# Attention bias in a decoder trunk: layout by key and head, or by head, and what of it is fetched

## What was changed

The small tensor in memory becomes one row per head (32 rows of 27 + 128 + 27 floats, the outer ones the mask value), stored by one transfer of 32 rows. A tile is laid out query x head x key. Both tiles are filled once with the mask value by GpSimd, and each group then fetches only the band: three transfers, each of 28 queries x 8 heads x 155 floats (a run of 620 bytes). The table product on TensorE is turned round (heads on partitions), so that the GpSimd reversal of `onehot` and the two fills of memory go. VectorE's bias operand is read with a step of one float instead of eight.

```diff
-    bias_rows_dram = nc.dram_tensor("bias_rows_dram", [NKV, BIAS_ROW, GROUP], F32)
+    BIAS_PARTS = 3
+    PART = WIN // BIAS_PARTS
+    PAD = PART - 1
+    BAND_ROW = PAD + WINDOW + PAD
+    bias_dram = nc.dram_tensor("bias_dram", [NH, BAND_ROW], F32)
...
-    bias = [place(f"bias{i}", [P, KEYS, GROUP]) for i in range(BIAS_SLOTS)]
+    bias = [place(f"bias{i}", [P, GROUP, KEYS]) for i in range(BIAS_SLOTS)]
...
             def load_bias(g):
                 if g == 0:
-                    sp.wait_ge(bias_stored, 48)
-                    sp.wait_ge(x_folded, 2)
-                elif g == 1:
-                    sp.wait_ge(ssq_done, 1)
+                    sp.wait_ge(bias_stored, 16)
+                if g < BIAS_SLOTS:
+                    sp.wait_ge(bias_masked, g + 1)
                 else:
                     sp.wait_ge(biased, 2 * (g - BIAS_SLOTS + 1))
-                src = bass.AP(tensor=bias_rows_dram, offset=(g * BIAS_ROW + 1) * GROUP, ap=[[GROUP, WIN], [1, KEYS * GROUP]])
-                sp.dma_start(bias[g % BIAS_SLOTS][0:WIN].rearrange("p k h -> p (k h)"), src).then_inc(bias_landed[g % BIAS_SLOTS], 16)
+                for first in range(0, WIN, PART):
+                    band = bias[g % BIAS_SLOTS][first:first + PART, :, KEYS - WINDOW - first - PART:KEYS - 1 - first]
+                    src = bass.AP(tensor=bias_dram, offset=g * GROUP * BAND_ROW, ap=[[1, PART], [BAND_ROW, GROUP], [1, PAD + WINDOW]])
+                    sp.dma_start(band, src).then_inc(bias_landed[g % BIAS_SLOTS], 16)
...
-            pool.wait_ge(bias_filled, 1)
-            for first in (0, KEYS):
-                pool.dma_start(bias_rows_dram.ap()[:, first:first + WIN, :].rearrange("g r h -> g (r h)"), bias_fill[0:NKV, :]).then_inc(bias_stored, 16)
-            pool.wait_ge(table_landed, 32)
-            nc.gpsimd.tensor_copy(onehot_back[0:NB, :], onehot[0:NB, ::-1]).then_inc(onehot_turned, 1)
...
             pool.wait_ge(bias_built, 1)
-            pool.dma_start(bias_rows_dram.ap()[:, WIN:KEYS, :].rearrange("g r h -> r g h"),
-                           bias_rows[:].rearrange("p (g h) -> p g h", g=NKV)).then_inc(bias_stored, 16)
+            pool.dma_start(bias_dram.ap(), bias_by_head[0:NH, :]).then_inc(bias_stored, 16)
+            pool.wait_ge(x_folded, 2)
+            nc.gpsimd.memset(bias[0][0:WIN], MASKED).then_inc(bias_masked, 1)
...
             def mask_bias(g):
-                rows = bias[g % BIAS_SLOTS][0:WIN, BAND:KEYS, :]
-                nc.gpsimd.tensor_tensor(rows, rows, key_mask[0:WIN, KEYS - BAND - 1::-1].unsqueeze(2).broadcast_to([WIN, KEYS - BAND, GROUP]),
+                rows = bias[g % BIAS_SLOTS][0:WIN, :, BAND:KEYS]
+                nc.gpsimd.tensor_tensor(rows, rows, key_mask[0:WIN, KEYS - BAND - 1::-1].unsqueeze(1).broadcast_to([WIN, GROUP, KEYS - BAND]),
                                         ALU.add).then_inc(bias_ready, 1)
+            pool.wait_ge(ssq_done, 1)
+            nc.gpsimd.memset(bias[1][0:WIN], MASKED).then_inc(bias_masked, 1)
...
-                                                              bias[old % BIAS_SLOTS][0:WIN, ::-1, 4 * half + j], 1.0, sink[0:WIN, heads.start + j:heads.start + j + 1],
+                                                              bias[old % BIAS_SLOTS][0:WIN, 4 * half + j, ::-1], 1.0, sink[0:WIN, heads.start + j:heads.start + j + 1],
...
-            pe.wait_ge(onehot_turned, 1)
-            nc.tensor.matmul(ps[:, 7, 0:NH], onehot_back[0:NB, :], table[0:NB, :], start=True, stop=True).then_inc(table_multiplied, 1)
+            pe.wait_ge(table_landed, 32)
+            nc.tensor.matmul(ps[0:NH, 7, 0:WINDOW], table[0:NB, :], onehot[0:NB, :], start=True, stop=True).then_inc(table_multiplied, 1)
```

More of the change, by code:

```diff
@@ L69, in build_trunk @@
     FG = FC // UNIT_K
-    BIAS_ROW = WIN + KEYS
     T_MLP = [WIN - FROM_ATTN, WIN - FROM_POOL]
@@ L224, in build_trunk @@
     place_at[0] = max(place_at[0], sq_end)
-    bias_rows = place("bias_rows", [P, NH])
     key_mask = place("key_mask", [P, KEYS])
@@ L230, in build_trunk @@
     k_t_at = place_at[0]
-    bias_fill = place("bias_fill", [P, WIN * GROUP])
-    onehot_back = place("onehot_back", [P, WINDOW])
-    assert WIN * GROUP + WINDOW <= NKV * KEYS
+    bias_by_head = place("bias_by_head", [P, BAND_ROW])
     place_at[0] = k_t_at
@@ L287, in build_trunk @@
         squared, ssq_done, rstd_ready = sem("squared"), sem("ssq_done"), sem("rstd_ready")
-        table_multiplied, bias_filled, bias_built, bias_stored = sem("table_multiplied"), sem("bias_filled"), sem("bias_built"), sem("bias_stored")
-        onehot_turned = sem("onehot_turned")
+        table_multiplied, bias_built, bias_stored = sem("table_multiplied"), sem("bias_built"), sem("bias_stored")
+        head_ssq_filled, bias_masked = sem("head_ssq_filled"), sem("bias_masked")
+        bias_padded = sem("bias_padded")
         bias_landed, bias_ready = [sem(f"bias_landed{i}") for i in range(BIAS_SLOTS)], sem("bias_ready")
@@ L421, in mask_bias @@
             def mask_bias(g):
-                pool.wait_ge(bias_landed[g % BIAS_SLOTS], 16 * (g // BIAS_SLOTS + 1))
-                rows = bias[g % BIAS_SLOTS][0:WIN, BAND:KEYS, :]
-                nc.gpsimd.tensor_tensor(rows, rows, key_mask[0:WIN, KEYS - BAND - 1::-1].unsqueeze(2).broadcast_to([WIN, KEYS - BAND, GROUP]),
+                pool.wait_ge(bias_landed[g % BIAS_SLOTS], 16 * BIAS_PARTS * (g // BIAS_SLOTS + 1))
+                rows = bias[g % BIAS_SLOTS][0:WIN, :, BAND:KEYS]
+                nc.gpsimd.tensor_tensor(rows, rows, key_mask[0:WIN, KEYS - BAND - 1::-1].unsqueeze(1).broadcast_to([WIN, GROUP, KEYS - BAND]),
                                         ALU.add).then_inc(bias_ready, 1)
+            pool.wait_ge(ssq_done, 1)
+            nc.gpsimd.memset(bias[1][0:WIN], MASKED).then_inc(bias_masked, 1)
             pool.wait_ge(kv_summed, 2)
@@ L559, in attend @@
                     act.wait_ge(k_turned, 1)
-                    act.wait_ge(bias_stored, 48)
+                    act.wait_ge(bias_stored, 16)
                     nc.scalar.activation(k_t[:, :, 0:OLD], ps[:, 2, :].rearrange("p (h q) -> p h q", h=NKV), ACT.Identity, scale=k_gain)
@@ L722, in first_h_lo @@
                                         ALU.subtract).then_inc(h_ready, 1)
-            nc.vector.memset(bias_fill[0:NKV, :], MASKED)
-            nc.vector.memset(head_ssq[:], 1.0).then_inc(bias_filled, 1)
+            nc.vector.memset(bias_by_head[0:NH, :], MASKED).then_inc(bias_padded, 1)
+            nc.vector.memset(head_ssq[:], 1.0).then_inc(head_ssq_filled, 1)
             dve.wait_ge(cols_landed, 16)
@@ L731, in _ @@
             dve.wait_ge(table_multiplied, 1)
-            nc.vector.tensor_copy(bias_rows[:], ps[:, 7, 0:NH]).then_inc(bias_built, 1)
+            dve.wait_ge(bias_padded, 1)
+            nc.vector.tensor_copy(bias_by_head[0:NH, PAD:PAD + WINDOW], ps[0:NH, 7, WINDOW - 1::-1]).then_inc(bias_built, 1)
             split_lo(U_KV + KV_ORDER.index(1))
@@ L749, in finish_kv @@
             def finish_kv(u):
-                dve.wait_ge(bias_filled, 1)
+                dve.wait_ge(head_ssq_filled, 1)
                 for b, rows in enumerate((OLD, WIN)):
```

## The program it belongs to

```python
bias = rel_bias[:, _t5_band_buckets()].astype(jnp.float32)     # distance n = BLOCK + i - j
bias = bias.reshape(N_KV_HEADS, GQA_GROUP, BLOCK, 2 * BLOCK)
mask = jnp.asarray(_band_mask(nb))[None, :, None, None]        # 0 <= distance < 128, key position >= 0
s = jnp.where(mask, s + bias, NEG_INF)
sink = sinks.astype(jnp.float32).reshape(N_KV_HEADS, GQA_GROUP)[:, :, None, None]
m = jnp.maximum(jnp.max(s, axis=-1, keepdims=True), sink)
p = jnp.exp(s - m)
p = p / (jnp.sum(p, axis=-1, keepdims=True) + jnp.exp(sink - m))
```

## Baseline

| what | value |
|---|---|
| time, median of 3 (lowest to highest) | 924.56 us (922.93 to 925.95) |
| profiled execution: span of the slowest core | 924.0 us; cores 911.5 to 924.0 us |
| granted TensorE clock, mean | 0.987 to 0.994 of full speed on every core |
| PE busy | 890.1 us (96%) |
| VectorE (DVE) / ScalarE (ACT) / GpSimd (POOL) busy | 689.7 / 589.5 / 95.9 us |
| DMA | 42952 packets, 301.36 MB, mean 326 GB/s; queue q1 97.9% of 16 engines |
| chain of waits that ended last | PE 50%, DMA 37%, DVE 6%, ACT 3% |
| bias added to scores, one head (L787, DVE) | x32, median 608 ns |
| key mask added to a bias tile (L425, POOL) | x4, 2244 to 6393 ns |
| weight unit, issue to landing | median 9.4 us |

### Its profile

How to read it: one execution, slowest core, us unless ns; L and a number is a source line. 1 busy time by engine, 2 the same in 40 slices (tenths; PEclk the granted TensorE clock), 3 DMA queues, 4 the chain that set the end, 5 groups by cost and what they waited for, 6 DMA issues and landing times.

```text
span 924.0 us, 10139 instructions; the slowest of 8 cores (911.5 to 924.0 us)
## 1 busy us (share of the span) xinstructions
PE 890.1 (96%) x3722; PEld 526.1 (57%) x3722; DVE 689.7 (75%) x834; ACT 589.5 (64%) x671; POOL 95.9 (10%) x154
## 2 busy tenths in 40 slices
PE   8988989999999999999999999899999999999897
PEld 5645656655556656656656556655555555544445
DVE  2868998867787787787787877568777877767766
ACT  2656677676666666676665767456666765656665
POOL 3351520610000000000000004420000000000000
PEclk9998999999999999999999999899999999999999
DMA  8999999999999999999999999999999999999995
GB/s 256 318 310 325 319 331 327 323 328 336 334 334 337 334 338 332 332 337 334 340 326 340 328 336 334 336 338 335 333 335 337 337 333 332 333 335 326 334 336 181
DMA packets 42952, 301.36 MB, mean 326 GB/s; under 512 B 5115, under 2 KB 5431, under 8 KB 6936
## 3 DMA queue, kind: packets, MB, share of 16 engines
q1 hardware_dynamic: 42440, 300.04, 97.9%
q0 software_dynamic: 464, 0.69, 0.3%
HBM read 300.41 MB, written 0.30 MB: 325 GB/s over the span
## 4 chain that ended last, share of the span: by engine, by line
PE 50%; DMA 37%; DVE 6%; ACT 3%; issue 2%; POOL 1%; SPq 0%; POOLq 0%; ACTq 0%
DMA raw<-in_w_units 29%; PE ps L964 12%; PE ps L965 12%; PE ps L963 12%; PE ps L953 10%; DMA raw<-in_w_last 8%; ACT w_hi L484 2%; DVE w_lo L689 2%; DVE probs L787 1%; PE ps L1151 1%; PE ps L1080 1%; DVE probs L803 1%; PE ps L1082 1%; POOL token_rstd L319 0%; PE ps L1204 0%
## 5 line engine op out<-in xcount | busy, mean ns | idle before, releaser
L689 DVE TENSOR_TENSOR w_lo<-raw,w_hi 128x2048 fp32r<-128x2048 f32 x227 | 519.5, 2300 | 124.2 <-ACT w_hi L484 121.8
L484 ACT CAST w_hi<-raw 128x2048 fp32r<-128x2048 f32 x227 | 430.2, 1904 | 130.2 <-DMA raw<-in_w_units 88.1
L963 PE MATMUL ps<-w_hi,h_win 128*84 128x512 f32 (+2 forms) x596 | 248.2, 416 | 8.1 <-DVE w_lo L689 8.0
L964 PE MATMUL ps<-w_lo,h_win 128*84 128x512 f32 (+2 forms) x596 | 235.8, 396 | 0.0
L965 PE MATMUL ps<-w_hi,h_win 128*84 128x512 f32 (+2 forms) x596 | 235.3, 395 | 0.0
L953 PE MATMUL ps<-raw,h_whole 128*84 128x512 f32 (+2 forms) x400 | 179.9, 592 | 0.0
L963 PEld LDWEIGHTS ps<-w_hi,h_win 128*84 128x84 f32 (+2 forms) x596 | 86.9, 146 | 67.7 <-DVE w_lo L689 14.8
L964 PEld LDWEIGHTS ps<-w_lo,h_win 128*84 128x84 f32 (+2 forms) x596 | 86.6, 145 | 51.6 <-issue 7.9
L965 PEld LDWEIGHTS ps<-w_hi,h_win 128*84 128x84 f32 (+2 forms) x596 | 86.5, 145 | 51.6 <-issue 0.6
L953 PEld LDWEIGHTS ps<-raw,h_whole 128*84 128x84 f32 (+2 forms) x400 | 58.0, 146 | 92.9 <-issue 84.8
L963 PE MATMUL ps<-w_hi,g_hl 128*82 128x512 f32 x176 | 73.6, 418 | 3.4 <-DVE w_lo L689 3.3
(11 more groups left out here) (157 smaller groups left out, 666.9 us busy)
## 6 DMA issues: line engine op xcount, KB each, us to landing
raw<-in_w_units SPq DMA_DIRECT2D x260, 1024.0 KB, 9.4
raw<-in_w_last SPq DMA_DIRECT2D x21, 1024.0 KB, 9.3
bias<-bias_rows_dram SPq DMA_DIRECT2D x4, 556.5 KB
x_all<-in_x SPq DMA_DIRECT2D x4, 424.0 KB, 13.2
raw<-in_w_last SPq DMA_DIRECT2D x4, 256.0 KB, 7.9
taps<-in_taps POOLq DMA_DIRECT2D x1, 352.0 KB, 8.0
out<-x_half SPq DMA_DIRECT2D x2, 128.0 KB, 1.8
pool_maps<-in_pool_maps POOLq DMA_DIRECT2D x1, 84.6 KB, 7.9
```

Of the source, the lines that this page charges most:

```text
L484: nc.scalar.copy(w_hi[:, s % HI_SLOTS], raw[u % LO_SLOTS][:]).then_inc(hi_split, 1)
L689: nc.vector.tensor_tensor(w_lo[u % LO_SLOTS][:], raw[u % LO_SLOTS][:], w_hi[:, s % HI_SLOTS].bitcast(F32), ALU.subtract).then_inc(lo_split, 1)
L963: nc.tensor.matmul(o, hi, w_hi[:, hi_at, k, :], start=(first and k == 0), stop=False)
L964: nc.tensor.matmul(o, hi, w_lo[lo_at][:, k, :], start=False, stop=False)
```

## A guess before measuring

DMA time was taken as the bound: 1.9 us less for bytes, at most 0.5 us less for store and fills, up to 4.4 us more for runs; between -2.4 and +2.5, likeliest about +1 us, so 925.5 us, range 921 to 931.

## Timing with the edit

Change in run time: -0.26%.

| | before | after |
|---|---|---|
| time, median | 924.62 us (22 runs) | 922.93 us (22 runs) |
| ratio | | 0.9974, 95% interval 0.9965 to 0.9983 |
| in us of before | | -2.4 us, -3.2 to -1.6 |
| profiled execution, slowest core | 924.0 us | 920.5 us |

The kernel is faster by 0.26%, a small gain clear of its interval. The chip has a slower state that lengthens some executions, so all ratios here are estimated from the others alone, and differ a little from the quotient of the medians shown (here 0.9982, or 1.7 us). The time predicted was 925.5 us, a change within noise but upwards; the measured median lies in the range of 921 to 931 us, but it moved the other way.

A forecast was written before the change was run, and what follows sets the result against it.

The forecast's parts named there:

- What bounds the kernel: Whole kernel: DMA engines bound it, packets filling 98.9% of 16 engines from 20 to 120 us; issuing queue waits 1.9 us for TensorE.
- The bytes: Bias fetches in the weight stream: 2.28 MB (7.1 us) replaced by 1.67 MB (5.2 us) at 320 GB/s, 1.9 us less.
- the small store: Store in pieces of 32 B, removed together with the two fills of memory: at most 0.5 us less.
- A price for each run: Band fetches, 2688 runs instead of 336: up to 26 ns extra for each packet, 4.4 us more.
- VectorE: Bias addition, 608 ns a head at stride eight: shortening it only lets TensorE wait earlier for the same stream.
- GpSimd's fills: Fills of the two tiles, ahead of the third folding of squares: TensorE asks for it later, with weights in flight meanwhile.
- a shorter addition on GpSimd: Bias addition shortened on GpSimd: only lets TensorE wait earlier for the same stream.

## Looking back

### Why the prediction missed the gain

**The measured outcome and its cause.** The kernel became 2.4 us faster (ratio 0.9974, 0.9965 to 0.9983). The main cause is the smaller fetch, 1.67 instead of 2.28 MB of bias among 300 MB of weights, in a kernel whose DMA engines are busy to 98% of the span. With the VectorE operand put back to a step of eight floats, the changed kernel still took 0.9983 of the time before (0.9972 to 0.9994). With the whole rows fetched, by head as in the change, it took 0.9997 (0.9984 to 1.0009). On one chip these two kernels had medians of 917.7 and 920.0 us, although the slower one has the faster additions. The band fetched in the old layout alone gave 0.9987 (0.9971 to 1.0004), which agrees but proves nothing by itself. In the table the places are those of the weight packets of 8192 B, mean of the 8 cores of one execution, each uncertain by 0.2 to 0.5 us.

| bias fetch; step of VectorE's operand | MB | ratio of the time | fetch held the engines | 4000th packet | the next 4000 |
|---|---|---|---|---|---|
| kernel before: whole rows; eight | 2.28 | 1 | 9.8 us | 120.9 us | 100.2 us |
| kernel before: whole rows; one | 2.28 | 0.9998 | 9.8 us | 121.1 us | 99.4 us |
| changed kernel: whole rows by head; one | 2.28 | 0.9997 | 12.6 us | 124.3 us | 98.7 us |
| kernel before: band; eight | 1.67 | 0.9987 | 8.7 us | 119.7 us | 100.0 us |
| changed kernel: band; eight | 1.67 | 0.9983 | 9.5 us | 120.4 us | 100.0 us |
| changed kernel: band; one | 1.67 | 0.9974 | 9.9 us | 120.7 us | 99.2 us |

The times follow the bytes and not the packets' own time: the three kernels with 2.28 MB are alike, from 9.8 to 12.6 us held, and the three with 1.67 MB are all below them by their middles. That it is the bytes that count is read from this table; no run varied the bytes and nothing else.

**What bounds the kernel: right.** The prediction said that the weight stream sets the end. Both traces of the slowest core show a DMA share of 0.99 to 1.01 from 40 us on, and at the end a chain of waits from landing to landing. Its reading that the issuing queue hardly waits for TensorE, 1.9 us, held on the slowest core alone: between 30 and 300 us it waited 35.5 us on core 1, by the two lines below, and 17.6 us on core 4. Core 1 was the quickest of all (911.5 us).

```profile
SPq L349 <- PE ps L965: 28.2, 24, 4.2
SPq L349 <- PE ps L953: 7.3, 6, 2.0
```

**The bytes: agree in size.** It took 2.28 MB off and put 1.67 MB on, at 320 GB/s: 1.9 us less, and at most 0.5 us for the small store. The measured 2.4 us (1.6 to 3.2) holds the 1.9 us. That both together give just 2.4 us is luck: the packets of the store and the fills of memory held the engines only about 0.1 us before and 0.06 us after.

**A price for each run: the step that failed.** The prediction added up to 26 ns for each of 2688 short runs, 4.4 us, and so turned a gain of up to 2.4 us into a loss of about 1 us as the likeliest. The packet records show that a run of 620 B did take 59 ns, 28 ns over the 31 ns of its bytes, as forecast. But the prediction charged only the new fetch so. The old runs of 6784 B took 466 ns instead of 339 ns by their bytes, and held the engines for 9.8 us, not 7.1; the new ones held them for 9.9 us. For the new fetch the price was right: with the band fetches left out, the 4000th weight packet came 9.7 us earlier, where 5.2 us of bytes and 4.4 us of surcharge make 9.6 us. It was the old fetch that the prediction priced 2.7 us too low. So the packets' time rose by 0.1 us, and not by the 2.5 us that 1.9 us less for the bytes and the full surcharge of 4.4 us make. A surcharge must be taken for both sides of a difference, from the same kind of row. Even so taken it gives no gain, and the time did fall. In the times no price of the short runs is seen at all: the same bytes gave 0.9983 in 2688 runs and 0.9987 in 336.

The Trainium skill, "DMA: Bandwidth & Descriptors", section "Why small descriptors are slow (HBM only)", states a fixed overhead of about 3 cycles for a packet on the engine's inner bus, and fixed metadata for each operation. The packet times here agree that a short run pays extra; the extra seen in them, 28 ns on 31, is far more than 3 cycles beside the 20 that 620 B would take by an estimate from the page's 32 bytes a cycle.

**VectorE: right in the main for the change, with little room.** It said that a shorter addition only lets TensorE wait earlier. With the step of one float alone on the kernel before, the additions fell from 608 to 430 ns and the time stayed (0.9998, 0.9978 to 1.0017). Yet the traces show a sign of it in the stream: from the 4000th to the 8000th packet the three kernels of the table with a step of one took 98.7 to 99.4 us, the three with a step of eight 100.0 to 100.2 us. With a step of one the issuing queue waited for TensorE at most 3 us on any core between 30 and 300 us, with a step of eight up to 44 us. And with each addition done twice, 13.8 us more, the changed kernel became 9.3 us slower: the buffers between the stream and TensorE were full, and the stream stopped. The clock had a large part in that: its stretches at half speed took 10.4 us from full speed in the first 300 us, mean of the cores, against 3.0 us in the changed kernel.

**GpSimd's fills: right.** Two fills of 1.5 us at 23 and 34 us; no wait of the issuing queue for them shows in the trace after. The prediction also allowed for a shorter addition on GpSimd: its key-mask additions took longer, 6851 instead of 4314 ns, and the trace shows nothing that waited for them.

**What stays open.** The sum of the packets' own times gives the change no gain (9.8 and 9.9 us), and behind all the fetches the stream has a lead of 0.2 us only; the times give 2.4 us. How a lead or a lag in the stream at 120 us reaches the end is not understood: the kernel with whole rows by head lagged 3.4 us there and ended with the kernel before. One profiled execution per kernel does not resolve it further: the 8000th weight packet was through at 221.0 us before and 219.8 us after, mean of the cores, with an uncertainty of about 0.4 us each. Nor is VectorE's share settled: 0.8 us of the 2.4 by the middles of 0.9974 and 0.9983, up to 2 us by their intervals. The head-by-head store was not tried by itself; with it and all the bytes there was no gain (0.9997), and the 1000th weight packet, behind the store, was through at 36.7 us before and 36.8 us after.

### What to carry to other kernels

Where a stream of weights fills the DMA engines, a side transfer can be paid for at the end even if it is small and early: price old and new by the same kind of row, and never put a surcharge on one side alone. In this kernel the bytes forecast the time better than the packets' own time; one case does not make that a rule. Before calling an engine free, look at the waits of every core, not of the slowest alone, and ask how much longer it could take until the buffers between it and the stream fill; here that was less than 14 us. A lead that the stream wins can be given back by TensorE's clock, so work removed is not always time removed.

### What the runs showed of the hardware that was not expected

- A VectorE operation on 84 x 212 floats took about 608 ns with one operand at a step of eight floats and about 430 ns at a step of one, in every trace of this study (three kernels with the step of eight, five with the step of one); the result's form and the other operand were the same. The Trainium skill, "SBUF — State Buffer", section "Door 1: The DMA port swizzle (why `[64,N]` ≈ `[32,N]`)", states that SBUF is read in lines of 16 bytes and that an access that moves to a new line each time is slower; a step of 32 bytes does so, and the rows agree.
- Runs of 6784 B from a small region that is read again and again, shifted by 32 bytes, took 466 ns each; runs of 8192 B of the weights took 390 ns. Longer runs can be the quicker ones.
- Runs of 848 B took 75 ns and of 620 B 59 ns, so that 2688 of them held the engines for 12.6 and 9.9 us.
- With twelve small fetches left out, six of eight cores were granted 0.81 of TensorE's speed from 66 to 226 us, and the kernel became 12.4 us slower than the kernel before. Cores 0 and 1, as busy before 60 us, kept full speed. What brought it on was not tried.
- With VectorE's additions done twice, TensorE's granted clock was 0.94 to 0.96 between 145 and 200 us on every core, where it was 1.00 in the changed kernel. TensorE had waited more before: it was busy 20.1 to 23.3 of the 25 us from 120 to 145 us, where it had 23.8 us.
